# First feed-forward stage of a two-block network: operands rounded on the scalar engine, norm and angles later, zero products ahead of the data

### What is the reference?

```python
D_MODEL = 1024; SEQ = 512; DEPTH = 2; D_FF = 2816
def rmsnorm(x, g):
    xf = x.astype(jnp.float32)
    y = xf * lax.rsqrt(jnp.mean(xf * xf, axis=-1, keepdims=True) + EPS)
    return (y * g.astype(jnp.float32)).astype(x.dtype)
def swiglu(h, w_in, w_out):
    gu = h @ w_in
    a, b = gu[..., :D_FF], gu[..., D_FF:]
    return (jax.nn.silu(a) * b) @ w_out
def rope_2(x, pos):
    half = x.shape[-1] // 2
    freqs = ROPE_THETA ** (-jnp.arange(half, dtype=jnp.float32) / half)
    ang = pos.astype(jnp.float32)[..., None] * freqs
    ...
def first_block(x, ...):
    for l in range(DEPTH):
        x = x + 0.5 * swiglu(rmsnorm(x, norm_ffn1[l]), w_ffn1_in[l], w_ffn1_out[l])
        h = rmsnorm(x, norm_mix[l])
        x = x + mixing_sublayer(h, w_in[l], ...)
        x = x + 0.5 * swiglu(rmsnorm(x, norm_ffn2[l]), w_ffn2_in[l], w_ffn2_out[l])
    return rmsnorm(x, norm_final)
```

### What was edited?

ScalarE rounds the input tiles (`xh`) and VectorE only subtracts (`xl`); the squares for the norm are taken afterwards. TensorE asks for the sum of the squares after the first half of pair 1 instead of after pair 0, makes the row after pair 1, and multiplies a third pair without waiting for the norm. The angles move from the norm to the place between the two FFN matrices. TensorE multiplies zeros four times before the first data come. In the first block the loop over the two layers becomes two copies of its body on TensorE, ScalarE and VectorE.

```diff
@@ -175,6 +175,8 @@
         start_d = sb("start_d", [P, 1 + KD])
+        start_l = sb("start_l", [P, KD])
+        gap("cos2", 480)
         root = sb("root", [P, 1])
...
@@ -330,6 +332,8 @@
         acc = Steps(sem("squares_dve"), "ACC")
+        warm_set = sem("warm_set_dve")
+        start_h = sem("start_operand_act")
         prep_sq = Steps(sem("prep_act"), "SQ")
...
@@ -507,12 +511,14 @@
             def ffn_in(f, n, idx, first_banks):
+                late = n == 0
+
                 def pair(j, at, it, first):
...
                     if first:
-
-                        pe.wait_ge(*resid.at(n * KD + (1 if j == 0 else KD - 1), "X"))
+                        if j < 2:
+                            pe.wait_ge(*resid.at(n * KD + (1 if j == 0 else KD - 1), "X"))
                     else:
...
@@ -525,15 +531,18 @@
                         last.then_inc(panel_done, 1)
-                        if first and j == 1 and half == 0:
-                            chain_bc(n, 7)
-                    if first and j == 0:
-                        pe.wait_ge(const_in, 16)
+                        if first and j == 1:
+                            if half == late:
+                                chain_bc(n, 7)
+                            elif late:
+                                pe.wait_ge(const_in, 16)
+                                chain_col(n, 6)
+                    if first and j == 0 and not late:
                         chain_col(n, 6)
 
-                for j in range(2):
-                    pair(j, idx + 2 * j, None, True)
-                with pe.Fori(1, KF // 2) as i:
+                for j in range(2 + 2 * late):
+                    pair(j, idx + 2 * j, f * KF + j, j < 2 + late)
+                with pe.Fori(1 + late, KF // 2) as i:
                     for j in range(2):
...
@@ -1025,7 +1034,10 @@
 
-            with pe.Fori(0, DEPTH) as l:
+            pe.wait_ge(warm_set, 1)
+            for _ in range(4):
+                pe.matmul(bank[7][:], rstd[:, 0:P], rstd[:], start=True, stop=True)
+            for l in range(DEPTH):
                 p0 = At(l * (LAYER1 // SLOTS), 0)
...
@@ -1093,18 +1105,20 @@
             def ffn_in(f, idx):
-                def pair(j, at, first):
+                def pair(j, at, first, second=True):
                     it = f * KF + j
...
                     act.activation(sa[:], ta[:], ACT.Silu).then_inc(fin_act.sem, 1)
-                    high(at + 1 + LEAD)
+                    if second:
+                        high(at + 1 + LEAD)
                     act.wait_ge(*fin.at(it, "U"))
...
 
+                late = f == 0
                 for j in range(2):
-                    pair(j, idx + 2 * j, j == 0)
+                    pair(j, idx + 2 * j, j == 0 or late, j == 1 or not late)
                 with act.Fori(1, KF // 2) as i:
...
@@ -1414,19 +1428,32 @@
             high(At(0, 0), True)
-            squares(0, lambda d: d in (1, 6) and high(At(0, 1 + d // 4), True))
-            high(At(0, LEAD), True)
+            act.wait_ge(vec_in, 16)
+            for d in range(KD):
+                if d % (KD // X_PARTS) == 0:
+                    act.wait_ge(x_part[d * X_PARTS // KD], 16)
+                act.activation(xh[:, d, :], x[:, d, :], ACT.Copy, scale=vecs[:, d:d + 1]).then_inc(start_h, 1)
+                if d == 2:
+                    high(At(0, 1), True)
+            high(At(0, 2), True)
+            squares(0, lambda d: d == 3 and high(At(0, 3), True))
+            high(At(0, 1 + LEAD))
+            high(At(0, 2 + LEAD))
             act.wait_ge(const_in, 16)
...
 
-            act.wait_ge(*trig.at(0, "s6"))
-            act.activation(sin2[64:96, :], ang[64:96, :], ACT.Sin, scale=-1.0).then_inc(trig_act.sem, 1)
-            act.activation(sin2[96:112, :], ang[96:112, :], ACT.Sin).then_inc(trig_act.sem, 1)
-            act.wait_ge(*trig.at(0, "c6"))
-            act.activation(cos2[64:112, :], turn[64:112, :], ACT.Sin).then_inc(trig_act.sem, 1)
-            with act.Fori(0, DEPTH) as l:
+            def rotations():
+                act.wait_ge(*trig.at(0, "s6"))
+                act.activation(sin2[64:96, :], ang[64:96, :], ACT.Sin, scale=-1.0).then_inc(trig_act.sem, 1)
+                act.activation(sin2[96:112, :], ang[96:112, :], ACT.Sin).then_inc(trig_act.sem, 1)
+                act.wait_ge(*trig.at(0, "c6"))
+                act.activation(cos2[64:112, :], turn[64:112, :], ACT.Sin).then_inc(trig_act.sem, 1)
+
+            for l in range(DEPTH):
                 p0 = At(l * (LAYER1 // SLOTS), 0)
                 ffn_in(l * 2, p0)
+                if l == 0:
+                    rotations()
                 ffn_out(l * 3 + 1, p0 + FFN_IN)
...
@@ -1520,7 +1547,7 @@
             def ffn_in(f, n, idx, first_banks):
-                def pair(j, a, b, at, first=False):
+                def pair(j, a, b, at, first=False, second=True):
                     it = f * KF + j
...
@@ -1530,14 +1557,16 @@
                     dve.tensor_tensor(u32[:], sa[:], tb[:], ALU.mult).then_inc(fin.sem, 1)
-                    low(at + 1 + LEAD)
+                    if second:
+                        low(at + 1 + LEAD)
                     dve.wait_ge(*fin_act.at(it, "UH"))
...
 
+                late = n == 0
                 dve.wait_ge(*chain.at(n, "RB"))
-                pair(0, *(bank[i] for i in first_banks), idx, True)
-                pair(1, bank[2], bank[3], idx + 2)
+                pair(0, *(bank[i] for i in first_banks), idx, True, not late)
+                pair(1, bank[2], bank[3], idx + 2, late)
                 with dve.Fori(1, KF // 2) as i:
...
@@ -2074,32 +2103,41 @@
             dve.memset(eps[:], EPS).then_inc(memsets, 1)
+            dve.memset(rstd[:], 0.0).then_inc(warm_set, 1)
             dve.memset(start_d[:, KD:KD + 1], 0.0).then_inc(rg.sem, 1)
+            low(At(0, 0))
             dve.wait_ge(vec_in, 16)
...
                 dve.memset(start_d[:, d:d + 1], 0.0).then_inc(resid.sem, 1)
-                prepare(0, d, 0)
-                if d in (0, 3):
-                    low(At(0, d // 3))
+                dve.memset(start_l[:, d:d + 1], 0.0).then_inc(prep.sem, 1)
+                dve.wait_ge(start_h, d + 1)
+                dve.scalar_tensor_tensor(out=xl[:, d, :], in0=x[:, d, :], scalar=vecs[:, d:d + 1],
+                                         in1=xh[:, d, :].bitcast(F32), op0=ALU.mult,
+                                         op1=ALU.subtract).then_inc(prep.sem, 1)
+                if d == 3:
+                    low(At(0, 1))
+            low(At(0, 2))
             for d in range(KD):
                 add_squares(0, d)
-                if d == 6:
-                    low(At(0, 2))
-            low(At(0, LEAD))
+                if d == 3:
+                    low(At(0, LEAD))
+            low(At(0, 1 + LEAD))
+            low(At(0, 2 + LEAD))
             dve.wait_ge(const_in, 16)
-
-            dve.wait_ge(pos_in, 16)
-            angles()
-            reduced("s", ang, 0.0, "A")
-            norm_chain(0, 7, lambda: reduced("c", turn, 0.25, "s6"))
+            norm_chain(0, 7)
             dve.tensor_copy(ident16[:], ident).then_inc(mask_set, 1)
             dve.tensor_copy(masks[:], cst[:, C_CAUSAL:C_KEEP]).then_inc(mask_set, 1)
-            with dve.Fori(0, DEPTH) as l:
+            for l in range(DEPTH):
                 p0 = At(l * (LAYER1 // SLOTS), 0)
...
                 n = l * 3 + 1
+                if l == 0:
+                    dve.wait_ge(pos_in, 16)
+                    angles()
+                    reduced("s", ang, 0.0, "A")
+                    reduced("c", turn, 0.25, "s6")
                 ffn_out(l * 2, n, p0 + FFN_IN)
...
```

### What does the profiler show before the change?

One profiled execution on the slowest core, in us unless ns is written; L12 is line 12 of the kernel. 1 busy time (PEld: TensorE's weight loads), 2 busy tenths in 40 slices (PEclk: granted clock), 3 DMA queues, 4 the chain that ended last, 5 costly groups with the idle time before them and its releaser, 6 DMA issues.

```text
span 2997.6 us, 36777 instructions
## 1 busy us (share of the span) xinstructions
PE 2915.8 (97%) x13442; PEld 2386.8 (80%) x13442; DVE 1446.1 (48%) x2087; ACT 998.0 (33%) x1546; POOL 0.2 (0%) x4
## 2 busy tenths in 40 slices
PE   8999999999999999999999999999998999999996
PEld 6888888788888887888887778888887777777775
DVE  6443346545544425443355554554425554455555
ACT  3222224333322313222123333232223344434453
POOL 0000000000000000000000000000000000000000
PEclk9999999999999999999999999999999998999998
DMA  4333232212233322333232212233332211122111
GB/s 141 98 93 103 84 117 78 71 49 91 92 101 95 105 91 92 97 93 104 84 117 85 70 43 91 85 102 94 98 105 78 71 51 48 50 78 71 43 42 57
DMA packets 69368, 251.67 MB, mean 84 GB/s; under 512 B 7696, under 2 KB 7824, under 8 KB 69008
## 3 DMA queue, kind: packets, MB, share of 16 engines
q1 hardware_dynamic: 68400, 246.46, 26.4%
q10 hardware_dynamic: 864, 3.79, 0.3%
HBM read 248.13 MB, written 2.10 MB: 83 GB/s over the span
## 4 chain that ended last, share of the span: by engine, by line
PE 92%; DVE 4%; ACT 2%; issue 1%; DMA 0%; DVEq 0%; SPq 0%; ACTq 0%
PE bank L476 25%; PE bank L478 25%; PE bank L477 25%; PE bank L584 1%; PE bank L585 1%; PE bank L586 1%; PE bank L639 1%; PE bank L649 1%; PE bank L829 1%; PE bank L815 1%; PE bank L840 1%; PE bank L706 1%; PE bank L759 1%; PE bank L786 1%; PE bank L771 1%
## 5 line engine op out<-in xcount | busy, mean ns | idle before, releaser
L476 PE MATMUL bank<-xh,wh 128*128 128x512 f32 x2384 | 943.8, 396 | 16.4 <-DVE start_d L2082 9.2
L478 PE MATMUL bank<-xh,wl 128*128 128x512 f32 x2384 | 932.1, 391 | 0.0
L477 PE MATMUL bank<-xl,wh 128*128 128x512 f32 x2384 | 932.0, 391 | 0.0
L1472 DVE TENSOR_TENSOR wl<-raw,wh 128x1024 fp32r<-128x1024 f32 x460 | 561.4, 1221 | 300.7 <-ACT wh L1079 300.0
L1079 ACT ACTIVATE wh<-raw 128x1024 fp32r<-128x1024 f32 x460 | 483.0, 1051 | 393.5 <-PE bank L478 247.5
L476 PEld LDWEIGHTS bank<-xh,wh 128*128 128x128 f32 x2384 | 450.5, 189 | 114.5 <-issue 18.5
L478 PEld LDWEIGHTS bank<-xh,wl 128*128 128x128 f32 x2384 | 450.0, 189 | 95.1
L477 PEld LDWEIGHTS bank<-xl,wh 128*128 128x128 f32 x2384 | 450.5, 189 | 93.0 <-issue 1.9
L476 PE MATMUL bank<-uh,wh 128*128 (+1 forms) x704 | 273.9, 389 | 0.0
L477 PE MATMUL bank<-ul,wh 128*128 (+1 forms) x704 | 273.9, 389 | 0.0
L478 PE MATMUL bank<-uh,wl 128*128 (+1 forms) x704 | 273.9, 389 | 0.0
(11 more groups left out here) (355 smaller groups left out, 2850.2 us busy)
## 6 DMA issues: line engine op xcount, KB each, us to landing
raw<-stream SPq DMA_DIRECT2D x460, 512.0 KB, 3.5
x<-x_t SPq DMA_DIRECT2D x4, 512.0 KB, 7.0
dec<-decay ACTq DMA_DIRECT2D x2, 1024.0 KB, 6.0
out<-x SPq DMA_DIRECT2D x8, 256.0 KB, 2.0
rp<-rope ACTq DMA_DIRECT2D x2, 512.0 KB, 6.5
cst<-const SPq DMA_DIRECT2D x1, 708.5 KB, 10.1
ffraw<-ff_w ACTq DMA_DIRECT2D x2, 316.0 KB, 10.2
posi<-pos SPq DMA_DIRECT2D x1, 256.0 KB, 10.3
```

What stands on the lines that cost most here:

```text
L476: pe.matmul(o, wh[:, s, c], rhs_h, start=first, stop=False)
L477: pe.matmul(o, wh[:, s, c], rhs_l, start=False, stop=False)
L478: return pe.matmul(o, wl[:, s, c], rhs_h, start=False, stop=last)
L1472: dve.tensor_tensor(wl[:, at.slot, :], raw[:, at.raw, :], wh[:, at.slot, :].bitcast(F32), ALU.subtract).then_inc(split_lo, 1)
```

### What were the times without the change?

| what | value |
|---|---|
| median of 3 executions | 3000.63 us (2996.49 to 3001.14) |
| the profiled execution: time, span | 2999.35 us, 2997.6 us |
| TensorE (PE) busy | 2915.8 us, 97% |
| VectorE (DVE) busy | 1446.1 us, 48% |
| ScalarE (ACT) busy | 998.0 us, 33% |
| mean granted TensorE clock | 0.983 |
| chain that ended last | PE 92%, DVE 4%, ACT 2%, issue 1% |

### What happened to the run time?

The edit hardly moved the run time (-0.47%).

The kernel with the change took 2988.60 us as a median of 7 executions (2976.87 to 2993.01), the kernel before 3000.63 us beside it (7 executions, 2996.20 to 3002.06). The ratio is 0.9953 with a 95% interval of 0.994 to 0.9967, which is 14.1 us less (9.9 to 18.0, as shares of 3000.63) and puts the time at 2986.5 us; the two medians differ by 12.0 us.

A forecast was written before the change was run, and what follows sets the result against it. TensorE was taken to bound this stretch; savings of 1.0, 2.4, 2.7, 1.3, 0.7 and 1.4 us sum to 9.5, less 0.4 for the angles: net 9.1 saved, 2991.5 us, range 2988 to 2996.5.

The forecast's parts named there:

- An earlier first product: Kernel start: with the first weight subtraction (1.22 us) out from between the first two operands, real products from about 8.2 us; 1.0 saved.
- Zero products: Kernel start: zero products take the slow stretch of TensorE's first products into the empty time before; about 2.4 us saved.
- The later sum with its slow norm products: Norm: sum of squares asked for behind 72 products instead of 48, 0.8 us waiting left; 2.7 saved, 0.7 on norm products.
- The second slow stretch: After the wait for the sum of squares: with no long idle, the products at half pace go; 1.3 us saved.
- pair 2's wait with small holes: Pair 2's start: three pairs of work hide the norm, so the 0.53 us wait and some small holes go; 1.4 saved.
- The angles: Between last pair and fourth output panel's split: nearly 10 us of VectorE moved in, panel due 16.5 us later; 0.4 lost.
- Unrolling the two layers: First block's loop over the two layers, written out as two copies: put at nothing, no gain or loss.
- its other side: Every stage: fetching the unrolled program stalls TensorE, some 12 us more than undo the gain, ending at 3004; slower 0.04.

### Why was the prediction right in kind and too small?

The forecast was 9.1 us less, 2991.5, with a range of 2988 to 2996.5; measured were 14.1 us less with an interval of 9.9 to 18.0, which is 2986.5. The direction and the mechanism at the start were right; two sizes were not: writing out the loop over the layers, put at nothing, gave 1.8 us, and the later sum gave 4.4 instead of 3.4. The main cause of the gain is the start: the change lets TensorE multiply without a hole and at full pace from its first product on, where the kernel before idled for the norm's sum and twice ran at half pace. From the arrival of x to the second FFN matrix the kernel before needs 253.80 us and the kernel after 243.08: 10.7 us, where the forecast had 9.5. The largest part is the place of the sum: put back behind the first pair alone it costs 8.7 us, 5.57 of them idle, the rest mostly products at a granted clock of 0.50.

- An earlier first product, forecast at 1.0 us: about right, 1.15, counted from the data's arrival, that is from the memset on VectorE that waits for the first part of x. From there to the first product it was 2.76 us, and is 1.61. That it doesn't show as an earlier start in the profile (9.74 against 9.18 us) is due to x itself, which came 1.7 us later there; it came as late (8.12 us) in a kernel whose start was that of before.
- Zero products, forecast at 2.4: the first twelve real products take 2.84 us instead of 5.29, and with the zero products taken out alone the second matrix came 2.2 us later after x, the first twelve at 5.15 us again. (The forecast counted thirteen in the 5.29 us; the thirteenth starts at their end. Its own figures, 5.29 less 3.0, make 2.3.) The Trainium skill's page "TensorE: Matmul & The Clock Gate", section "What's actually happening", says that "the default state is throttled, and activity releases the throttle"; the trace agrees: after 5.90 us of zero products, 48 real ones took 10.96 us.
- The later sum with its slow norm products, forecast at 2.7 + 0.7 us with 0.8 of waiting left: this step was under-sized. The sum was ready 0.15 us ahead of TensorE, no wait was left, and the stretch shrank from 5.26 to 0.88 us, 4.4 instead of 3.4. No row gave the 0.8. Besides TensorE's asking later, the squares were summed 18.0 us after the arrival of x, before 20.0; an estimate from these times is that with the old 20.0 some 1.9 us of waiting would have stayed (the norm's products start 18.15 us after x). That the rounding on ScalarE brought this is argued from the timeline and was not taken apart by a run.
- The second slow stretch (1.3) and pair 2's wait with small holes (1.4): together about as forecast, as two misses nearly cancel. The first half of pair 1 ran in 5.58 us where it took 7.26 (28.23 to 35.49), 1.7 less; the hole ahead of pair 2 was 0.7.
- The angles, forecast to cost 0.4 between the matrices: TensorE's weight load waited 0.36 us there, at 267.62, for the fourth output panel's split, which stood behind the angles on VectorE and the cosine and the rounding on ScalarE; its products there came about 0.2 us late (starts at 267.30, 267.62 and 267.96, where 0.23 apart is usual). This lies behind the start of the second matrix and so isn't in the 10.7.
- "Unrolling the two layers I put at nothing": this step failed. The jump back of the layer loop had cost ScalarE 2.39 and VectorE 2.48 us of standing still at the second layer's start, with a packet of program fetched inside each stand, and TensorE waited 1.37 us for the split behind it. With the loop alone written out as two copies, these waits went and the second layer's first FFN gained 1.8 us, exactly as in the kernel after. The forecast had looked for a price of the copies (some 12 us on its other side, for which no row stood and of which nothing was seen) and not for one of the jump. The page "Runtime: NRT & Kernel Launch" of the Trainium skill, section "Instruction fetch mechanics", says that a taken branch to a target outside what is loaded waits for a fetch; this trace agrees, with 2.39 and 2.48 us.

Shown by stages are thus 10.7 + 1.8 = 12.5 us, less the 0.2 of the angles, against 9.1 forecast for all of it. The rest up to 14.1 lies inside the interval (the medians alone differ by 12.0) and is not assigned: the granted clock of the whole span differs between executions of the same kernel (0.982 to 0.988 over seven), and the spread that goes with it, 16 us, is larger than that rest. A lasting effect of the change on that clock isn't seen: in the second block, which the change leaves alone, the kernel before needed 701.6 us, and three variants of the kernel after with the same program there (no zero products; the sum asked for behind pair 0; the third pair waiting for the norm) needed 702.9 to 704.0. The 692.6 us of the kernel after's own profile are luck of that execution.

### What carries over to other kernels?

A wait at a kernel's start can cost TensorE more than its length, since products at half pace follow it (here 8.7 us for 5.57 of idling); look for work that needs the late value later, and put the request for it behind that work. At the jump back of a loop with a long body engines can stand still (here two, for 2.4 us each), where the profile names "issue" as the releaser; look at that place before pricing a written-out loop at nothing. When the clock of late stages scatters, compare the traces at landmarks, and count from the event that a load's arrival sets.

### What did the runs show of the hardware that was not expected?

- The first part of x came at 6.42, 6.92, 7.02, 8.12, 8.13 and 8.33 us in six traces, and not by kernel: 6.42 and 8.12 belong to the same start. The spread is 1.9 us, and the first product moves with it.
- Zero products don't make the pace safe when a gap follows: with 2.35 us of idling behind them pair 0 took 10.96 us, in another execution, with 1.93 us, the granted clock was 0.86 over the pair and it took 12.46.
- In the second block the same 3150 products kept TensorE busy for 650.7 us in one execution and 642.3 in another, at a granted clock of 0.94 and 0.95 over some 700 us, with the other engines' work the same.
- A granted clock of 0.84 over 11 us near 1711 us stood in the kernel before and in the one with only the loops written out, and not in the kernel after: some 1.5 us in the second layer, far behind the changed start.
